# The samples' masked copies of V made by ScalarE in a hybrid decoder layer on eight cores

**Profiler page.** One profiled execution on the slowest core, in us unless ns is written; L12 is line 12 of the kernel. 1 busy time (PEld: TensorE's weight loads), 2 busy tenths in 40 slices (PEclk: granted clock), 3 DMA queues, 4 the chain that ended last, 5 costly groups with the idle time before them and its releaser, 6 DMA issues.

```text
span 976.3 us, 16426 instructions; the slowest of 8 cores (968.4 to 976.3 us)
## 1 busy us (share of the span) xinstructions
PE 907.1 (93%) x5513; PEld 464.6 (48%) x5513; DVE 449.0 (46%) x665; ACT 372.2 (38%) x613; POOL 180.2 (18%) x302
## 2 busy tenths in 40 slices
PE   3977799899899989998999999999999999999994
PEld 2433344544545454443475464645554444444442
DVE  3074547747672786579522121212113444444434
ACT  2355575486566554422321121111122333333332
POOL 6401501240140123222120000000011112112211
PEclk9897999899999999999899999999999999999998
DMA  9995107413525767953139952050530222122111
GB/s 185 158 197 121 60 7 204 170 51 89 160 88 87 207 216 204 186 147 104 44 46 167 168 86 43 2 86 1 87 99 11 82 92 82 57 92 92 52 51 55
DMA packets 72090, 100.88 MB, mean 103 GB/s; under 512 B 4411, under 2 KB 55227, under 8 KB 71993
## 3 DMA queue, kind: packets, MB, share of 16 engines
q1 hardware_dynamic: 42377, 70.43, 24.1%
q0 software_dynamic: 29632, 29.40, 20.8%
HBM read 101.87 MB, written 28.18 MB: 133 GB/s over the span
## 4 chain that ended last, share of the span: by engine, by line
PE 78%; DVE 8%; issue 5%; ACT 4%; DMA 2%; POOL 1%; DVEq 0%; SPq 0%; ACTq 0%; POOLq 0%
PE pg L807 30%; PE pg L1026 17%; PE pg L666 8%; PE pg L1046 6%; PE pg L782 5%; PE pg L664 4%; PE pg L698 2%; PE pg L1054 1%; ACT junk L1073 1%; ACT xtok L1073 1%; DVE L L1484 1%; DVE ctmp L1693 1%; DMA u<-uds 1%; PE pt L648 1%; DMA hst<-xp 1%
## 5 line engine op out<-in xcount | busy, mean ns | idle before, releaser
L807 PE MATMUL pg<-xn2T,slot 128*128 128x512 bf16 (+1 forms) x1600 | 291.6, 344 | 0.0
L807 PEld LDWEIGHTS pg<-xn2T,slot 128*128 128x128 bf16 x1600 | 156.1, 98 | 131.2 <-issue 7.3
L1026 PE MATMUL pg<-wdn,hid 128*128 128x512 bf16 (+1 forms) x748 | 166.5, 379 | 0.0
L1679 DVE TENSOR_TENSOR hid<-hid,pg 128x512 bf16<-128x512 bf16 (+1 forms) x110 | 65.2, 593 | 203.8 <-PE pg L807 199.3
L1073 ACT ACTIVATE hid<-pg 128x512 bf16<-128x512 f32 (+1 forms) x110 | 57.3, 522 | 236.1 <-PE pg L807 236.0
L1026 PEld LDWEIGHTS pg<-wdn,hid 128*128 128x128 bf16 (+1 forms) x748 | 73.0, 99 | 84.3 <-issue 0.4
L473 POOL TENSOR_SCALAR ss<-ss 128x1 f32<-128x1 f32 (+1 forms) x68 | 24.2, 356 | 415.5 <-ACT junk L1073 197.5
L1046 PE MATMUL pg<-wpgs,xn3T 128*128 128x512 bf16 (+1 forms) x272 | 65.6, 385 | 3.4 <-DVE xn3T L1822 3.4
L1815 DVE TENSOR_TENSOR hd<-hd,pg 128x512 f32<-128x512 f32 (+1 forms) x34 | 23.4, 687 | 87.1 <-PE pg L1026 87.1
L666 PE MATMUL pg<-xnT_odd,win 128*128 128x512 bf16 x256 | 58.1, 387 | 5.0 <-DVE lnB L1549 3.3
L666 PE MATMUL pg<-xnT_even,win 128*128 128x512 bf16 x256 | 59.3, 393 | 1.5 <-DVE xnT_even L1437 1.5
(11 more groups left out here) (225 smaller groups left out, 1113.3 us busy)
## 6 DMA issues: line engine op xcount, KB each, us to landing
u<-uds SPq DMA_DIRECT2D x64, 135.0 KB, 4.4
hst<-xp SPq DMA_DIRECT2D x16, 512.0 KB, 5.7
h1s<-hst SPq DMA_DIRECT2D x16, 512.0 KB, 5.1
hd<-h1s SPq DMA_DIRECT2D x16, 512.0 KB, 4.0
yp<-yb SPq DMA_DIRECT2D x16, 512.0 KB, 3.1
xst<-xp SPq DMA_DIRECT2D x13, 512.0 KB, 5.1
win<-w_in POOLq DMA_DIRECT2D x5, 1024.0 KB, 24.2
slot<-wg POOLq DMA_DIRECT2D x5, 1024.0 KB, 11.4
```

Source lines behind the costliest of these rows:

```text
L807: ins = e.matmul(bk[:, :cn], lhsT=w[:, k, 128 * n:128 * n + 128], rhs=xn2T[min(col, 3)][:, k, c0 - 512 * min(col, 3):c0 - 512 * min(col, 3 ...
L1026: ins = e.matmul(bk[:r, :], lhsT=hid[:, k, tok(i)], rhs=wd[:, k, 512 * half:512 * half + 512], start=(k == 0), stop=(k == 21))
L1679: e.tensor_tensor(out=h_, in0=h_, in1=B.at(("ff", k_, 1))[:, :cn], op=ALU.mult).then_inc(*N("hid", k_))
```

**Starting point.**

| what, slowest core (7) | value |
|---|---|
| median time, 3 runs | 976.88 us |
| profiled execution / its span | 977.87 / 976.3 us |
| spans of the 8 cores | 968.4 to 976.3 us |
| busy share TensorE, VectorE, ScalarE | 93%, 46%, 38% |
| chain that ended last: TensorE, VectorE | 78%, 8% |
| ScalarE copy of a head's states, `S0b`, 128x2048 | 1.90 us each, 4 of them |

**Task.**

```python
def step(s, inp):                       # one chunk of the HGRN2 scan
    qi, ki, vi, gi = inp
    b = jnp.cumsum(gi, axis=2)
    b_last = b[:, :, -1:, :]
    q_dec = qi * jnp.exp(b)
    k_inv = ki * jnp.exp(-b)
    o_inter = jnp.einsum('bhtk,bhkv->bhtv', q_dec, s)
    scores = jnp.where(mask, jnp.einsum('bhtk,bhsk->bhts', q_dec, k_inv), 0.0)
    o_intra = jnp.einsum('bhts,bhsv->bhtv', scores, vi)
    s_new = jnp.exp(b_last[:, :, 0, :])[..., None] * s + jnp.einsum(
        'bhsk,bhsv->bhkv', ki * jnp.exp(b_last - b), vi)
    return s_new, o_inter + o_intra
...
h = h + jnp.concatenate([o_a, o_b], axis=-1) @ w_out
xn2 = _rmsnorm(h, norm_ffn)
h = h + (jax.nn.silu(xn2 @ w_ffn_gate) * (xn2 @ w_ffn_up)) @ w_ffn_down
```

**Patch.** The broadcast multiply of VectorE (one instruction a head, 64x2048) goes. ScalarE makes `vm` with 16 activations of 64x128 a head, each a copy with a column of the mask as per-row scale. For head 0 they stand between units 3 and 4, for heads 1, 2 and 3 ahead of units 10, 14 and 18; VectorE did them ahead of units 7, 11, 15 and 19. The signal `vm` moves to ScalarE's semaphore. Consumers and buffers stay.

```diff
@@ -40,8 +40,8 @@
 
 SAMPLE_SIGNALS = dict(
     pe=("inS_ps", "ktS_ps", "scS_ps", "hist_ps", "st_ps", "oS_ps", "Sn_ps", "soS_ps", "lnS_ps"),
-    act=("fS", "qS", "ogS", "cgS", "lfS", "E1S", "E2S", "ktS", "S0b", "sqoS", "sqzS", "msqS", "rso_ln", "rso_S", "rs_ln_ln", "rs_lnS", "z_actS"),
-    dve=("cstS", "vS", "ufs_new", "bS", "qdS", "nkS", "Yout", "scmS", "ufs", "scp_sb", "scs_sb", "vm", "Sn", "oS",
+    act=("fS", "qS", "ogS", "cgS", "lfS", "E1S", "E2S", "ktS", "S0b", "sqoS", "sqzS", "msqS", "rso_ln", "rso_S", "rs_ln_ln", "rs_lnS", "z_actS", "vm"),
+    dve=("cstS", "vS", "ufs_new", "bS", "qdS", "nkS", "Yout", "scmS", "ufs", "scp_sb", "scs_sb", "Sn", "oS",
          "ctmp", "zS_sum", "zS", "zbS", "sso_S", "var0S", "varS", "muS", "mrS", "z_rsS", "z_lnS", "o_rsS", "catS"),
     pool=("Sn_scaled",))
 SEMAPHORE = {name: "samples_" + engine for engine, names in SAMPLE_SIGNALS.items() for name in names}
@@ -1332,6 +1332,17 @@
             e.wait_ge(*W("ff_ps0", k_))
             a(hid[:, 4 * j + n, c0:c0 + cn], B.at(("ff", k_, 0))[:, :cn], AF.Silu).then_inc(*N("gs", k_))
 
+        def v_masked(h):
+
+            if h:
+                e.wait_ge(*W("Sn_ps", h - 1, 3))
+            else:
+                e.wait_ge(*W("ctok", 3, 3, 3))
+                e.wait_ge(*W("vS"))
+            for i in range(NSEQ):
+                ins = a(vm[:TS, i, :], VS[:TS, 128 * h:128 * h + 128], AF.Copy, seqmask[:, i:i + 1])
+            ins.then_inc(*N("vm", h))
+
         def samples(k_):
             if k_ == 7:
                 e.wait_ge(*W("ktS_ps"))
@@ -1343,6 +1354,8 @@
                 if h:
                     e.wait_ge(*W("oS_ps", h - 1))
                 a(S0b[:], S0_in[:, h % 2, :, :], AF.Copy).then_inc(*N("S0b", h))
+            elif k_ in (10, 14, 18):
+                v_masked((k_ - 6) // 4)
             elif k_ == 20:
                 e.wait_ge(*W("zS"))
                 e.wait_ge(*W("scS_ps"))
@@ -1377,6 +1390,7 @@
         for c in range(4):
             ln_out(3, c)
         unit(3)
+        v_masked(0)
         unit(4)
         h_square(12)
         h_norm(12)
@@ -1698,15 +1712,6 @@
                 e.wait_ge(*W("cstS"))
             e.tensor_reduce(out=zS[:, c, :], in_=ctmp[:].rearrange("p i t j -> p (i t) j"), axis=mybir.AxisListType.X, op=ALU.add).then_inc(*N("zS_sum", c))
 
-        def states_S(h):
-
-            if h:
-                e.wait_ge(*W("Sn_ps", h - 1, 3))
-            else:
-                e.wait_ge(*W("ctok", 3, 3, 3))
-            e.tensor_tensor(out=vm[:TS, :, :], in0=VS[:TS, 128 * h:128 * h + 128].unsqueeze(1).to_broadcast([TS, NSEQ, 128]),
-                            in1=seqmask[:].unsqueeze(2).to_broadcast([TS, NSEQ, 128]), op=ALU.mult).then_inc(*N("vm", h))
-
         def states_out(h, bs):
             for b in bs:
                 e.wait_ge(*W("Sn_ps", h, b))
@@ -1721,8 +1726,6 @@
                                 in1=smask[:].rearrange("p i t -> p (i t)").unsqueeze(1).to_broadcast([TS, 4, TS]), op=ALU.mult).then_inc(*N("scmS"))
             if k_ in (8, 9, 10, 11):
                 hist_out(k_ - 8)
-            if k_ in (7, 11, 15, 19):
-                states_S((k_ - 7) // 4)
             if k_ in (8, 12, 16, 20):
                 h = (k_ - 8) // 4
                 e.wait_ge(*W("oS_ps", h))
```

**After the run.** The kernel needs nearly the same time, 0.45% less.

The changed kernel takes 973.41 us (median of 10 runs, 970.46 to 976.19), the kernel before 978.26 us in 10 runs. The ratio is 0.9955, 95% interval 0.9936 to 0.9974: about 4.4 us faster, with 2.5 to 6.3 us in the interval. Two of the runs of the kernel before were disturbed (1088.94 and 1104.03 us); ratios leave such runs out, in the experiments too, and its eight others have a mean of 977.7 us.

A forecast was written before the change was run, and what follows sets the result against it. VectorE was taken as the bottleneck where the change acts, busy 38.9 of 40 us from 430 to 470 us. The gain, 7.2 less about 0.7, is 6.5 us: 976.9 becomes 970.4 us, range 967.3 to 975.0.

The forecast's parts named there:

- The price of the two waits, 7.2 us: TensorE waits for `vm` 0.63 us (head 2) and 3.45 us (head 3); lower clock behind the second costs 3.1 us more.
- ScalarE pays but it is hidden: ScalarE's copies take 3.5 to 4.8 us a head; Silus of units 10, 14, 18 up to 1.5 us late, covered by banks.
- It just arrives free: Unit 19's multiply on VectorE comes about 4.5 us earlier, near 463 us; TensorE finds its bank free at about 464.3.
- The residue, under 1 us: Behind unit 19's multiply under 1 us of TensorE's loss may stay; about 0.7 was taken off the 7.2 us.

**Why the direction was right and the gain smaller than forecast.**

The main cause of the outcome: near the end of the samples' work, from about 430 to 468 us, VectorE has more to do than fits into TensorE's pace, and TensorE waits for it, first for the masked copies `vm`. (A unit of the FFN is 16 matmuls by TensorE, a Silu by ScalarE and a multiply by VectorE; the last two free the PSUM banks that TensorE takes again six takes later.) The change takes two of its 2.27 us multiplies out of this part (those of heads 2 and 3). TensorE's stretch from the samples' transposes ahead of unit 7 to their norms ahead of unit 22 shrank from 69.1 to 66.4 us in the mean of 8 cores, and the kernel's time by about 4.4 us, to 973.4 us (ratio 0.9955, 0.9936 to 0.9974). With VectorE still multiplying at ScalarE's new places the stretch stayed at 68.75 us; with only heads 2 and 3 on ScalarE the whole gain was there (64.4 us). The gain is smaller than forecast because two new waits for VectorE, 0.80 and 0.99 us, and a lower clock behind them, 1.7 us, took the place of those removed.

**The price of the two waits, 7.2 us: right for the slowest core.** The forecast put TensorE's two waits for `vm` and the lower clock behind the second at 7.2 us. The waits of 0.63 and 3.45 us vanished. The lower clock cost 3.1 us on core 7, the slowest, but less on others: the two `vm` matmuls behind the wait and the 16 of the unit took 0.85 and 5.00 us on core 0, where core 7 had 1.01 and 6.31; against 0.59 and 3.63 us at full clock that is 1.6 us. That the busy times of TensorE from 380 to 500 us are alike (113.66 to 113.69 us on four cores) doesn't make the cores alike, as a matmul at the lower clock counts as busy too. Four of the eight cores have this shorter stretch, 68.5 us. On core 7 the stretch without these losses is 69.9 - 7.2 = 62.7 us, so the mean of the cores had 69.1 - 62.7 = 6.4 us to give, not 7.2.

**ScalarE pays but it is hidden: right.** The forecast for ScalarE's copies was 0.22 to 0.3 us for an activation and 3.5 to 4.8 us for a head; the trace has 388 ns for one, but they overlap, and 16 take 4.77 us, 0.298 each. From one start to the next that is (4.77 - 0.39) / 15 = 0.292 us. The Trainium skill, ScalarE: Activation LUTs, section "What ACT_TABLE_LOAD costs", gives 186 ns + 0.833 ns an element with immediate operands, about 93 ns for each operand with one value a row, and an overlap of about 93 ns back to back. An estimate from that page for 128 elements with a scale column is 386 ns, 293 ns from start to start; the trace agrees (388 and 292). Unit 18's Silu started 5.17 us behind unit 17's, before the change 3.45: it was 1.7 us late (forecast: up to 1.5), and TensorE didn't wait for it. Head 0's copies, put between units 3 and 4, cost TensorE nothing. With 15 of the 16 activations left out for heads 1 to 3, TensorE's waits were 0.80 and 0.95 us, as good as unchanged. This holds only while VectorE is late: with two of VectorE's sums cut short it waited 1.00 us for that Silu.

**"It just arrives free": this step failed.** The forecast had VectorE's multiply for unit 19, which frees a bank for head 3's last sample matmuls, start about 4.5 us earlier, at 463 us, so that it ends at 463.7, 0.6 us ahead of TensorE's need at 464.3. The trace can be compared by counting from the first of head 2's sample matmuls, which starts at 441.58 us on the slowest core after, and on the slowest core before at 443.07:

```profile
443.07 0.20 PE L852 MATMUL pg<-scmS,VS 64*128 64x64 bf16 x1
```

Counted so, the multiply starts at 24.51 us before and at 20.46 after: 4.05 us earlier, not 4.5. TensorE is through with unit 20 at 20.49 us, where the forecast's 464.3 meant 21.2; the forecast had left the freed 0.63 us wait in TensorE's arrival. Both errors have the same sign: the multiply ended 0.65 us after TensorE's arrival instead of 0.6 us ahead of it, and TensorE waited 0.80 us. The state subtraction behind that multiply, which frees the bank of the next matmuls, was left out of the sum; it cost 0.99 us. And the clock, which the forecast had at full speed from there on, fell again behind these two short waits: 5.30 against 3.63 us for unit 21.

**The residue, under 1 us: mis-sized.** The forecast left under 1 us of the 7.2 in place. Measured, it is 0.80 + 0.99 + 1.67 = 3.5 us, the last term for the lower clock. So 7.2 - 3.5 = 3.7 us is left, just what the stretch gained from the slowest core before to the slowest after (69.9 to 66.2). That these 3.5 us are VectorE's lateness was shown by cutting two of its sums short, about 3.1 us less work: both waits vanished, the clock stayed at 1.00, and the stretch fell to 62.8 us, ratio 0.9930 (0.9911 to 0.9949). The forecast for the change was 970.4 / 976.9 = 0.9933, about what this kernel takes, though it leaves part of the work out.

**Time and chances.** 970.4 us was forecast, 973.41 measured, inside 967.3 to 975.0. Faster by over 0.5% had the chance 0.70; the measured 0.45% (0.26 to 0.64) falls just within 0.5%, which had 0.25. Some 0.8 us of the distance is the base: the forecast started from 976.9 us, the median of 3 runs, and the undisturbed runs of the same kernel have a mean of 977.7. The rest is the gain, 4.4 us instead of 6.5. The stretch explains 2.7 us (mean) to 3.7 us (slowest core) of the measured 4.4; both lie inside the interval of 2.5 to 6.3 us, and the parts right ahead of the stretch and behind it take the same time in both kernels. Times and stretches agree only to about 2 us: with VectorE multiplying at ScalarE's places the time fell by 2.3 us and the stretch by 0.4.

**What to carry to other kernels.**

When a wait for an overloaded engine is removed, the next thing that engine delivers becomes the wait. So follow both engines past the wait, recompute the waiting engine's arrival with all freed time in it, and list every bank that it takes in the next two units: a forecast margin of 0.6 us between two engines, as here, should be priced as a wait. Only work taken out between the last moment at which the loaded engine idles and the point where it is late counts: two of the four multiplies here. Moving two other multiplies of VectorE a unit earlier, to where it idled, gained nothing, as it then idled 2.49 us at the next unit. And work moved to a second engine is hidden only behind the first one's lateness: once that is gone, the first waits for the second (1.00 us here).

**What the runs showed of the hardware.**

After waits of about 0.8 and 1.0 us, the second ending 1.6 us after the first, TensorE's clock fell for a moment on some cores and not on others. Of its two levels, 2.4 and 1.2 GHz, the lower one is granted where the profile's windows show 0.50, as from 466 to 468 us on core 5 of the changed kernel. From 455 to 480 us the mean granted clock was below 1.00 on 8 of 8 cores of the changed kernel. With two convolution multiplies of VectorE moved a unit earlier it was so on 5 cores, with 1 of 16 copies by ScalarE for heads 1 to 3 on 4, the waits being the same; with heads 0 and 1 back on VectorE (waits of 0.45 and 0.95 us) on none. Where it fell, one unit took 5.2 to 5.3 us instead of 3.62. What decides between the two was not tried; a difference of 1.7 us in this kernel can be this alone.

VectorE's addition of the bias right behind its last sum began 0.46 us after the sum in the changed kernel, and 0.10 us after it with heads 0 and 1 back on VectorE:

```profile
460.53 2.22 DVE L1712 TENSOR_REDUCE zS<-ctmp 128x64 f32<-128x1984 f32 x1
462.85 0.43 DVE L1757 TENSOR_TENSOR zS<-zS,vec 128x256 f32<-128x256 f32 x1
```

Both wait for the same signal of the sum, so the extra 0.36 us, which is the difference between their first waits (0.80 and 0.45), has no cause that the traces show. It is no scatter: all eight cores of the four kernels in which VectorE makes no `vm` have 0.46 us there, and no core of the three in which it makes two or four (the kernel before, VectorE at the new places, heads 0 and 1 back) does. It is also most of why unit 19's multiply came only 4.05 us earlier and not 4.5.
